# Seven of eleven idle TensorE products moved behind a branch, in each of two layers

### Which function is being tuned?

```python
def hierarchical_moe(h, w_group, b_group, w_router, b_router, w_gate, w_up, w_down):
    t = h.reshape(B * L, D)
    g_logits = (t @ w_group + b_group).astype(jnp.float32)
    g_prob = jax.nn.softmax(g_logits, axis=-1)
    g_sel = jnp.argmax(g_logits, axis=-1)
    p_group = jnp.take_along_axis(g_prob, g_sel[:, None], axis=-1)
    e_logits = (t @ w_router + b_router).astype(jnp.float32).reshape(T, N_GROUPS, EXPERTS_PER_GROUP)
    e_in = jnp.take_along_axis(e_logits, g_sel[:, None, None], axis=1)[:, 0]
    top_v, top_i = lax.top_k(e_in, TOP_K_INNER)
    p_in = jax.nn.softmax(top_v, axis=-1)
    ...
    for e in range(N_EXPERTS):
        hid = jax.nn.silu(t @ w_gate[e]) * (t @ w_up[e])
        y = y + combine[:, e:e + 1] * (hid @ w_down[e])
```

### Which lines change?

Per layer, four idle products stay ahead of the branch and seven become the first instructions of the short path's body, ahead of `sort(0)`. The total of products executed stays the same, as does everything on the other engines.

```diff
@@ -810,7 +810,7 @@
                 mm_halves(ps[:, 5, 2 * NE:3 * NE], ones, member[:, 1, :], start=False, stop=True).then_inc(
                     s.rank_done.sem, 1)
-                keep_warm(11)
+                keep_warm(4)
 
                 def sort(half):
 
@@ -901,6 +901,7 @@
                     pe.wait_ge(*s.y_stored.at(NE * NBLK + 1))
                     pe.br(f"pe_joined_{l}")
                 with nc.body(f"pe_short_{l}", valid_engines=[mybir.EngineType.PE]):
+                    keep_warm(7)
                     sort(0)
                     for e in range(NE):
                         pe.wait_ge(gate_up_in[l][e % AHEAD], 32 * (e // AHEAD + 1))
```

### What did one profiled run look like?

One profiled execution on the slowest core, in us unless ns is written; L12 is line 12 of the kernel. 1 busy time (PEld: TensorE's weight loads), 2 busy tenths in 40 slices (PEclk: granted clock), 3 DMA queues, 4 the chain that ended last, 5 costly groups with the idle time before them and its releaser, 6 DMA issues.

```text
span 986.8 us, 14551 instructions
## 1 busy us (share of the span) xinstructions
PE 913.4 (93%) x5948; PEld 623.5 (63%) x5948; DVE 470.8 (48%) x1049; ACT 224.9 (23%) x433; POOL 9.9 (1%) x21
## 2 busy tenths in 40 slices
PE   4899999799799999998889999979988999999886
PEld 3458888687765555544474888868886555555445
DVE  0378899796441111111158689989364111111113
ACT  2102332201311122221231133321032222211113
POOL 1000100000000000000000001000000000000000
PEclk9999999999799999999999999999989999999999
DMA  9999522479959999999984944242965999999961
GB/s 287 407 408 406 193 94 102 169 267 421 398 214 404 424 423 425 424 422 425 415 331 169 346 175 171 86 151 105 408 276 199 382 424 425 422 425 425 423 285 44
DMA packets 85831, 305.89 MB, mean 310 GB/s; under 512 B 4240, under 2 KB 6912, under 8 KB 69376
## 3 DMA queue, kind: packets, MB, share of 16 engines
q1 hardware_dynamic: 85344, 304.44, 77.3%
q0 software_dynamic: 416, 0.46, 0.6%
HBM read 303.84 MB, written 1.05 MB: 309 GB/s over the span
## 4 chain that ended last, share of the span: by engine, by line
PE 68%; DMA 12%; DVE 10%; SPq 5%; ACT 2%; issue 2%; DVEq 0%; ACTq 0%
PE ps L848 18%; PE ps L550 16%; DMA space<-in_w_up 9%; PE ps L863 9%; PE ps L505 6%; PE ps L773 5%; DVE space L1277 3%; SPq L475 3%; PE ps L573 3%; DVE space L1419 3%; DMA space<-in_w_in 2%; PE ps L638 2%; PE ps L827 2%; PE ps L954 1%; PE ps L496 1%
## 5 line engine op out<-in xcount | busy, mean ns | idle before, releaser
L848 PE MATMUL ps<-space,hT 128*64 128x256 f32 x2048 | 240.1, 388 | 16.9 <-DMA space<-in_w_up 12.8
L848 PEld LDWEIGHTS ps<-space,hT 128*64 128x64 f32 x2048 | 145.4, 139 | 95.3 <-DMA space<-in_w_up 16.0
L550 PE MATMUL ps<-hT,space 128*128 128x256 f32 x768 | 170.5, 380 | 1.8 <-DMA space<-in_w_in 1.8
L550 PEld LDWEIGHTS ps<-hT,space 128*128 128x128 f32 x768 | 144.2, 190 | 24.2 <-ACT space L1023 2.6
L863 PE MATMUL ps<-space,rstd 128*64 128x512 f32 x512 | 124.0, 605 | 0.0
L505 PEld LDWEIGHTS ps<-const,space 128*128 128x128 f32 (+1 forms) x564 | 61.5, 143 | 97.5 <-issue 86.1
L1654 DVE COPY space<-ps 128x256 f32<-128x256 f32 x64 | 27.2, 424 | 198.7 <-PE ps L848 198.7
L505 PE MATMUL ps<-const,space 128*128 128x128 f32 (+1 forms) x564 | 95.6, 291 | 19.2 <-DMA space<-in_conv_w 9.4
L1144 ACT COPY space<-ps 128x512 f32 x64 | 37.7, 589 | 285.6 <-PE ps L505 285.6
L1419 DVE SCALAR_TENSOR_TENSOR space<-space,taps 128x256 f32<-128x256 f32 x232 | 92.3, 477 | 0.0
L1277 DVE SCALAR_TENSOR_TENSOR space<-space,silu_c 128x512 f32<-128x512 f32 x108 | 81.2, 752 | 3.8
(11 more groups left out here) (178 smaller groups left out, 737.0 us busy)
## 6 DMA issues: line engine op xcount, KB each, us to landing
space<-in_w_gate SPq DMA_DIRECT2D x64, 1024.0 KB, 17.2
space<-in_w_up SPq DMA_DIRECT2D x64, 1024.0 KB, 18.9
space<-in_w_down SPq DMA_DIRECT2D x64, 1024.0 KB, 20.5
space<-in_w_ada SPq DMA_DIRECT2D x24, 2048.0 KB, 14.2
space<-in_w_in SPq DMA_DIRECT2D x14, 2048.0 KB, 18.4
space<-in_w_out SPq DMA_DIRECT2D x4, 2048.0 KB, 7.7
space<-in_w_attn_out SPq DMA_DIRECT2D x2, 2048.0 KB, 9.5
space<-in_w_conv_out SPq DMA_DIRECT2D x2, 2048.0 KB, 8.5
```

What stands on the lines that cost most here:

```text
L550: last = mm(ps[:, bank + n // 2, (n % 2) * T:(n % 2 + 1) * T], piece.item[:, c, n * P:(n + 1) * P], hT[:, c, :], start=c == 0, stop=c == D ...
L848: last = mm(ps[g * BLK:(g + 1) * BLK, 0, 0:FE], xe[:, buffer, c, :], wt[g][:, c, :], start=c == 0, stop=c == DC - 1)
```

### How fast was the old version?

| what | before |
|---|---|
| time, median of 3 runs | 984.1 us (981.22 to 985.11) |
| the profiled execution: its time / its span | 988.57 us / 986.8 us |
| mean granted TensorE clock | 0.979 |
| TensorE busy | 913.4 us (93%) |
| VectorE busy | 470.8 us (48%) |
| idle products, line 502, all places | 19.1 us, 128 records |
| chain that ended last | TensorE 68%, DMA 12%, VectorE 10%, queue of SyncE 5% |

### What was predicted before the run?

The prediction took the serial stretch between routing and the first expert, once per layer, as uncovered, so a later sort shifts the rest. Plus 1.4 us and plus 1.2 us sum to 2.6 us, or 986.7 us; predicted 986.5 us, range 982.5 to 989.2.

### Faster or slower?

Change in run time: +0.78%.

The changed kernel took 992.62 us as a median of 4 runs (989.5 to 995.03), the kernel before 982.88 us (981.22 to 985.11); the ratio is 1.0078, 95% interval 1.0052 to 1.0104. In a second comparison it was 1.0066 (1.0039 to 1.0092). So the change makes the kernel slower by about 7 us.

What follows compares the result with a forecast made beforehand.

Steps and rivals of the forecast that it cites:

- The weight transfers stand still, so a delay passes one to one: Between routing and first expert: transfers stand with full buffers, busy share 0.07 at 270 to 275 us; a later sort shifts the rest.
- TensorE's sequencer runs ahead of the array and takes the branch soon after the flag; then the array waits for code: At each layer's branch: code comes about 7 us after the flag under saturated transfers, less where idle; products ahead hide it.
- First layer, plus 1.4 us: First layer's short path: 14 records of 0.195 us, 2.7 us, behind the code's arrival, less about 1.3 us from the clock's rise.
- Second layer, plus 1.2 us: Second layer's short path: 14 records of 0.22 us behind code estimated at 735.5; sort starts near 738.6, not 737.3.
- The other side: gap and products change places and the clock gives 1.5 us back: First layer: branch issued only after products ran, clock warmed before the sort, about 1.5 us gained, 982.6 us; no separate chance given.

### Why was the prediction wrong?

The largest cause that is shown: in the first layer TensorE can't run the first instruction of the short path until its code has come, 6.7 to 7.2 us after the flag in nine of eleven traces, and four products ahead of the branch don't bring the code sooner; seven products put behind it run when the sort could have run. With four ahead, the seven behind alone cost 3.9 us (2.3 to 5.6) of the 6.6 us that the first layer's part of the change cost in that comparison: with them the sort started 11.5 to 11.8 us after the rank products in four traces, without them 8.5 and 8.7 us.

The second cause is measured and not explained: only four products stand ahead. With four ahead and none behind, the kernel was 2.7 us (0.8 to 4.5) slower when only the first layer was changed, 2.6 us (-0.1 to 5.1) when only the second was, and 5.4 us (3.2 to 7.7) when both were. The parts were timed in separate comparisons and together are more than the whole change (6.5 us, 3.8 to 9.1, and in the first comparison 0.78%, 0.52 to 1.04%), so how the whole divides between the two causes is known only roughly.

The prediction had the first cause and put nothing for the second. Its sum gave 2.6 us, from 984.1 to 986.7 us, and it put the time at 986.5 us, in a range up to 989.2; measured were 992.6 us.

Point by point:

- *The weight transfers stand still, so a delay passes one to one.* Borne out. In the first layer they still ran when the sort started (busy share 0.98 at 264 to 266 us in before), but stood still ahead of the first expert (0.07 at 270 to 275 us). From the first expert's first turn in the first layer (the record that ends that expert's first step) to the rank products of the second layer it took 452.6 to 454.3 us in all eleven traces, while the stretch ahead of it, from the first layer's rank products, varied from 18.1 to 24.3 us; from the second layer's first turn to the end it took 236.9 to 237.8 us. Nothing was won back later.
- *TensorE's sequencer runs ahead of the array and takes the branch soon after the flag; then the array waits for code.* Borne out where there was a gap: with eleven products ahead and a gap, the path's first product came 6.9 to 7.2 us after the flag, with four ahead 6.7 to 7.0 us, although the products ahead ended 2 to 3 us sooner. After the change TensorE idled 5.46 us there and not 3.93. The operands of the sort's first half were there before the products' end at 260.34 us, the one-hots at 259.96; the 261.2 us that the prediction gave for the sort's operands is when those of its second half were ready, and enters no term. The Trainium skill, page "Runtime: NRT & Kernel Launch", section "Instruction fetch mechanics", has a taken branch to a page outside the engine's window fetch it by DMA before execution goes on. These gaps in the first layer agree; that they end up to 7.2 us after the flag is this kernel's figure. In the second layer a packet of the instruction queue that fits the short path's code started 0.2 to 1.1 us before the flag in ten of eleven traces, so there the taking of the branch can't be what set it off.
- *First layer, plus 1.4 us.* This is the step that failed, in size. It read the one profiled execution of before (988.57 us) as the usual one and took its gap of 3.93 us as always there. Of five traces with eleven products ahead, two had no gap: the sort followed the products at once, 6.0 and 6.2 us after the rank products. Averaged over the traces the stretch from the rank products to the first expert's first turn went from 20.4 to 23.9 us, plus 3.5. Against the three traces with a gap alone (mean 21.9) it is plus 2.0: the 14 records ran at half clock and moved the sort by 3.0 us and not 2.7, and the sort got back about 1.1 us by its higher clock (4.4 to 5.4 us for both halves, against 5.5 to 6.4) and not 1.3. The other 1.5 us of the 3.5 come from the two traces without a gap. Timed, the first layer's change alone cost 5.1 us (2.9 to 7.5) on one chip and 6.6 us (4.5 to 8.7) on another. Against the profiled execution of before alone that stretch grew by only 0.4 us, as more of it had run at half clock there: the sort's second half took 2.86 us and not 2.08, the first expert's 32 products 5.36 us and not 3.67.
- *A cost without the seven products.* Not in the prediction, which put it at nothing. It is the second cause above: 2.7 us for the first layer, 2.6 for the second, 5.4 for both. In the first layer all six traces with four ahead had the late code, against three of five with eleven. Among the six traces in which TensorE had waited 1.20 us ahead of the rank products, the two with eleven ahead had the code in time and the four with four ahead had it late. In the second layer, of the two traces with four ahead and none behind, one waited for code until 4.6 us after the flag, and the other did not (18.2 us to the first turn, against 17.8 and 18.0 with eleven ahead at the same half clock). That fewer products ahead lose those executions in which the code would have come in time is argued from these counts and not shown; no run made the code early or late at will.
- *Second layer, plus 1.2 us.* About right: the code was put at 735.5 and came at 735.27, the sort at 738.6 and it started at 738.28. By the traces the stretch grew from 16.6 to 18.1 us, plus 1.6, but part of that is the clock that the rank products already had: at full clock there it went from 15.9 us (four traces) to 16.9 (one), at half clock from 17.8 and 18.0 us to 18.2 and 19.3, so about 1 us at equal clock. Timed alone, the second layer cost 2.8 us (-0.1 to 5.6), a size that the comparison hardly parts from nothing, as the kernel before against itself gave -0.2%. With four ahead and none behind it cost 2.6 us too, so the timed runs don't show that the products behind the branch cost anything in this layer.
- *The other side: gap and products change places and the clock gives 1.5 us back.* Not so: the gap grew instead of moving. The sort did meet a higher clock (first half 2.71 us and not 3.76), but it started 2.8 us later, counted from the rank products.

By the traces the two layers give 3.5 + 1.6 = 5.1 us, or 4.5 at equal clock in the second. The whole change measured 6.5 us (3.8 to 9.1) in the comparison with more runs. The difference is inside the interval and was not found in any one place. Moving the short path's code in memory by seven products, without changing what is executed, gave 0.9986 (0.9956 to 1.0016), so nothing points to the place of the code.

### What carries over to other kernels?

Filler that covers a branch belongs ahead of it: there it runs in the shadow of the code's arrival, and behind the target it is plain work on the path (3.9 us in this kernel's first layer). Before you take a gap in a profile as a fact of the kernel, see where the profiled execution's time stands among the timed ones; a wait that comes in some executions only needs several traces, and a change near it can alter how often it comes. A change that moves work from one place to another is two changes: test the leaving and the arriving apart, and one layer at a time. Here taking the products away from ahead of the branch cost time even where nothing was put behind it.

### What was unexpected of the hardware?

The arrival of a branch target's code has more than one value. In the first layer, under saturated transfers, it was 6.7 to 7.2 us after the flag in nine traces, and at most 4.1 and 4.0 us in two, both with eleven products ahead. In the second layer, with transfers nearly idle, it was 1.7 and 1.9 us in two traces, at most 1.4 and 2.9 us in two more with four ahead, and 4.6 us in one with four ahead and none behind. The code can be followed in the trace by the packets of the instruction queue; which packet carries the short path's code is read from the times, as the packets don't say it. Queue table of after, stretch 259 to 260.5 us, and of the kernel with only the code moved, 257 to 258.5 us:

```profile
DMA packets 86, 0.64 MB, mean 429 GB/s; under 512 B 3, under 2 KB 3, under 8 KB 14
...
q8 instruction: 1, 0.02, 4.0%
```

```profile
DMA packets 148, 0.63 MB, mean 418 GB/s; under 512 B 2, under 2 KB 2, under 8 KB 143
...
q8 instruction: 1, 0.02, 4.0%
```

One packet of 0.02 MB, among 429 and 418 GB/s of weights, starts 3.6 to 5.1 us after the flag in after and 1.1 to 2.6 us after it in the other, and in each TensorE goes on 1.5 to 3.2 us behind it. The starts of the single packets, read from all eleven traces, make this sharper. In the first layer's nine late cases a packet starts 4.3 to 4.6 us after the flag and the short path's first record follows 2.4 to 2.6 us behind it (five of them have another packet 0.4 to 1.1 us after the flag); in the two early cases it starts 1.5 and 1.6 us after the flag. In the second layer it starts 0.2 to 1.1 us before the flag in ten of eleven traces, and 1.6 us after it in the one with the gap of 4.47 us. Queue table of before, second layer, 732 to 733.5 us, where the flag is written at 733.53:

```profile
DMA packets 7, 0.05 MB, mean 33 GB/s; under 512 B 2, under 2 KB 2, under 8 KB 2
...
q8 instruction: 1, 0.02, 4.4%
```

Where TensorE waited for it, the code was there 2.4 to 3.1 us behind its packet's start in both layers, under saturated transfers and under idle ones. So the late cases are those in which the packet starts late, and not those in which it travels longer. What makes it start before the flag, 1.5 us or 4.4 us after it stays open. The kernel marks a place ahead of the rank products for a hint of each branch (`branch_hint`); a packet ahead of the flag can't have waited for the branch to be taken, so the hint may have asked for it, but no run left the hint out. Nor did any run change the transfers alone, so that saturated transfers are what delays the packet in the first layer is not shown.
